# Where the first chunk of each activation lies: 64 bytes back, with a gap behind it

## The chip, the cores and the metric

The kernel runs on one core of a Trainium2 chip. Its time is the device time of one execution in microseconds; lower is better. One execution was also taken with the hardware profiler.

## The reference

Three transformer layers over 256 tokens of width 1024 (batch 1), in float32. Layer 0 is latent attention (low-rank queries and keys with rotary parts, 8 heads of 128), layer 1 is chunked band attention with a table of relative biases (16 heads of 64), layer 2 mixes block attention and stick-breaking attention (8 heads of 64 each) through sigmoid gates, with modulation from a conditioning vector. Layers 0 and 1 end in a gated feed-forward network of width 2816 (silu), layer 2 in one with a causal convolution of width 3 and gelu. Cut to what matters here:

```python
def swiglu(h, w_gate, w_up, w_down):
    return (jax.nn.silu(h @ w_gate) * (h @ w_up)) @ w_down
...
        x = x + rms_norm(y, attn_post_g[layer])
        h = rms_norm(x, ffn_pre_g[layer])
        f = swiglu(h, ffn_w_gate[layer], ffn_w_up[layer], ffn_w_down[layer])
        x = x + rms_norm(f, ffn_post_g[layer])
```

Nearly all the arithmetic is in such products of an activation with a weight matrix.

## The kernel before

Activations are kept transposed, as chunks of 128 features x 256 tokens: a tile such as hh has 8 chunks side by side, ph and pl (the hidden layer of a feed-forward network) have 22. The tensor engine multiplies in fp32r, and to keep the precision each operand is split in a high and a low part. hh and hl are the two parts of the normed input of a stage, qh and ql those of the input of layer 1's queries, ph and pl those of the hidden layer, cqh and cql those of layer 0's low-rank activations, oh and ol those of an attention's output. A product of one 128x128 weight tile with one chunk is three matmuls (`product`, L445 to L452): weight high by activation high (L448), weight high by activation low (L449), weight low by activation high (L450). Each has its own weight load, which runs beside the matmul ahead of it. The activation chunk is the moving operand (256 columns), the weight tile the stationary one. In `tokens` (L476 to L491) it is the other way round: the chunk is stationary and four weight tiles move, 512 columns.

Weights come in one stream of pieces of 16 tiles (1 MB). The sync engine loads them to four buffers s_raw, ScalarE copies each to a high part s_whi (L788), rounded to fp32r, and VectorE subtracts to get the low part s_wlo (L1175); there are three buffers of each. The names of the stream are those of the stages: wa, wuk, wuv, wuq and wo0 (attention 0), gu0 (gate and up) and dn0 (down), wkv_v, wkv_k, wq1 and wo1 (attention 1), gu1, dn1, win_v, win_k, win_q, win_g, wbr and wout (layer 2's mixing), up2 and dn2. Every engine has its program in a fixed order, and they meet by semaphores.

Three loops feed `product`. `lead` starts a stage as its chunks get ready: chunk by chunk, several outputs side by side. `tiles` is the bulk: for each output tile all chunks from 0 up (8 products for hh, 22 for ph), then the next output tile, without a pause so long as weights are there. `out_chunk` adds one chunk to all eight outputs. In the attention stages the products are mixed by `_mixed` with scores, transposes and values (L541, L552, L569), which are fp32 matmuls.

Tensors in SBUF are laid out in the order of their creation, each padded to 32 bytes per partition. `shift` makes a tensor of some bytes that nothing uses, to move what comes behind it. By the sizes in the code, s_raw, s_whi, s_wlo and xT all start at a multiple of 128 bytes. The 960 bytes of the first shift put hh and hl 64 bytes past such a multiple; after them 64 bytes bring yb and adacc back to one. The memory shared by the stages (the tensors made inside `ExitStack` scopes: cqh, cql, oh, ol, Q, K, V, S, PT, ph, pl, qh, ql and the biases) begins 64 bytes past a multiple, and as the sizes in it are multiples of 128, all of them start there. A chunk is 1024 bytes and a weight tile 512, so each chunk and each tile has the rest of its tensor.

Of the kernel before, what the change touches and what calls it, by code (L numbers as in the profile page):

```python
# [8 lines left out]
F32R = mybir.dt.float32r  # L9
# [4 lines left out]
T = 256  # L14
P = 128
D = 1024
FF = 2816
NF = FF // P
# [171 lines left out]
        return self.sem  # L190


class Once:


# [66 lines left out]
def build(nc, a):  # L262
    ctx = ExitStack()
    with ctx:
        def sb(name, shape, dt=F32, scope=ctx):
            return scope.enter_context(nc.sbuf_tensor("s_" + name, shape, dt))

        def shift(n, scope=ctx):

            shifts.append(sb(f"shift{len(shifts)}", [P, n // 4], F32, scope))  # L270
# [13 lines left out]
        whi = [sb(f"whi{i}", [P, PIECE * P], F32R) for i in range(SPLIT)]  # L284
        wlo = [sb(f"wlo{i}", [P, PIECE * P], F32R) for i in range(SPLIT)]
        xT = sb("xT", [P, 8, T])
        shift(960)
        hh = sb("hh", [P, 8, T], F32R)
        hl = sb("hl", [P, 8, T], F32R)
        shift(64)  # L290
        yb = sb("yb", [P, 8, T])
        adacc = sb("adacc", [P, 2048])
        cols = sb("cols", [P, NCOL])
# [18 lines left out]
        class Att:  # L312
            def __init__(self, scope, tag, nq, nk, out=None, probs=None):
                self.oh, self.ol = out or (sb("oh" + tag, [P, 8, T], F32R, scope), sb("ol" + tag, [P, 8, T], F32R, scope))
                self.Q, self.K = sb("Q" + tag, [P, nq, T], F32, scope), sb("K" + tag, [P, nk, T], F32, scope)
                self.V = sb("V" + tag, [P, 2, 1024], F32, scope)
                self.S = [sb(f"S{tag}{i}", [P, 2, 384], F32, scope) for i in range(2)]
                self.PT = [sb(f"PT{tag}0", [P, 2, 384], F32, scope),
                           sb(f"PT{tag}1", [P, 2, 384], F32, scope) if probs is None else probs]
# [6 lines left out]
        ph, pl = {}, {}  # L326
        for layer in range(3):
            with ExitStack() as scope:
                ph[layer] = sb(f"ph{layer}", [P, NF, T], F32R, scope)
                pl[layer] = sb(f"pl{layer}", [P, NF, T], F32R, scope)  # L330
        with ExitStack() as scope:
            A1 = Att(scope, "1", 8, 8, (hh, hl), yb[:, 0:3, :].rearrange("p a b -> p (a b)").rearrange("p (a b) -> p a b", a=2))
            qh, ql = sb("qh", [P, 8, T], F32R, scope), sb("ql", [P, 8, T], F32R, scope)
            bias1 = sb("bias1", [P, 16, T], F32, scope)
        with ExitStack() as scope:
            A2 = Att(scope, "2", 8, 8)
# [1491 lines left out]
```

## Time and profile before

| | us |
|---|---|
| median of 2 timed runs | 1086.36 |
| lowest and highest | 1084.51, 1088.21 |
| profiled execution, whole | 1089.53 |
| profiled execution, span from first to last instruction | 1087.6 |
| TensorE busy | 1006.9 (93%) |
| VectorE (DVE) busy | 722.6 (66%) |
| ScalarE (ACT) busy | 533.5 (49%) |
| GpSimd (POOL) busy | 32.1 (3%) |

The mean granted clock of TensorE was 0.955 of its full speed. PE is TensorE's matmuls, PEld its weight loads. Matmuls overlap in its pipeline: each is listed with a modelled end, so that the time from the start of one to the start of the next is shorter than the listed duration, and has to be read from start times, or from the count in a stretch in which the engine doesn't stop.

### The profile page before, as it was taken

How to read it: one execution, taken by the hardware profiler on the slowest of the kernel's cores; microseconds unless marked ns; L12 is line 12 of the kernel's file. 1: busy time of each engine (PE TensorE's matmuls, PEld its weight loads, DVE VectorE, ACT ScalarE, POOL GpSimd, SP SyncE). 2: the span in 40 equal slices, each digit the busy share in tenths (PEclk: the TensorE clock that was granted, in tenths of full speed). 3: DMA queues.
4: the chain of work that ended last, by engine and by line, in shares of the span. 5: the costliest groups of instructions: out<-in, count | busy, mean ns of one | idle time of the engine just before them, and what ended most of it. 6: DMA issues, size and time to landing. Idle time of an engine off the chain costs nothing.

```text
span 1087.6 us, 18728 instructions
## 1 busy us (share of the span) xinstructions
PE 1006.9 (93%) x7940; PEld 963.9 (89%) x7940; DVE 722.6 (66%) x1248; ACT 533.5 (49%) x806; POOL 32.1 (3%) x50
## 2 busy tenths in 40 slices
PE   5979899999997979989999998998889989999997
PEld 5958899999996978889999996897779979999996
DVE  5845587777649747579877776545443776888762
ACT  6615464444334536555444443446545456666641
POOL 0000000000004000000000002000120000000000
PEclk9959999999998989999999997999989999999999
DMA  7512356666743732338675873452324344545541
GB/s 262 219 62 78 117 191 235 233 222 249 270 158 160 298 116 80 119 126 313 237 273 192 334 265 155 155 193 79 116 78 155 135 176 156 184 176 187 191 155 39
DMA packets 27874, 194.17 MB, mean 179 GB/s; under 512 B 3088, under 2 KB 3344, under 8 KB 4880
## 3 DMA queue, kind: packets, MB, share of 16 engines
q1 hardware_dynamic: 27792, 192.99, 48.7%
q8 instruction: 62, 1.02, 0.4%
q14 instruction: 20, 0.16, 0.0%
HBM read 191.93 MB, written 1.05 MB: 177 GB/s over the span
## 4 chain that ended last, share of the span: by engine, by line
PE 67%; DVE 15%; ACT 13%; issue 3%; DMA 1%; POOL 0%; SPq 0%; DVEq 0%; ACTq 0%
PE bank L448 19%; PE bank L450 18%; PE bank L449 18%; ACT s_whi L788 6%; PE bank L541 2%; DVE s_wlo L1175 2%; DVE s_xT L1297 2%; DVE s_tmp L1618 2%; PE bank L487 2%; DVE s_tmp L1620 2%; PE bank L489 1%; PE bank L488 1%; PE bank L569 1%; DVE s_tmp L1293 1%; PE bank L552 1%
## 5 line engine op out<-in xcount | busy, mean ns | idle before, releaser
L1175 DVE TENSOR_TENSOR s_wlo<-s_raw,s_whi 128x512 fp32r<-128x512 f32 (+1 forms) x352 | 369.8, 1092 | 160.0 <-ACT s_whi L788 159.7
L448 PE MATMUL bank<-s_hh,s_whi 128*128 128x256 f32 x1560 | 447.1, 287 | 26.1 <-DVE s_wlo L1175 13.3
L449 PE MATMUL bank<-s_hl,s_whi 128*128 128x256 f32 x1560 | 441.0, 283 | 0.0
L450 PE MATMUL bank<-s_hh,s_wlo 128*128 128x256 f32 x1560 | 440.8, 283 | 0.0
L788 ACT ACTIVATE s_whi<-s_raw 128x1024 fp32r<-128x1024 f32 (+2 forms) x223 | 303.4, 1385 | 238.3 <-PE bank L450 222.7
L448 PEld LDWEIGHTS bank<-s_hh,s_whi 128*128 128x128 f32 x1560 | 299.3, 192 | 34.9 <-issue 16.1
L450 PEld LDWEIGHTS bank<-s_hh,s_wlo 128*128 128x128 f32 x1560 | 302.0, 194 | 0.0
L449 PEld LDWEIGHTS bank<-s_hl,s_whi 128*128 128x128 f32 x1560 | 300.0, 192 | 0.1
L448 PE MATMUL bank<-s_ph,s_whi 128*128 128x256 f32 x528 | 147.8, 280 | 0.6 <-DVE s_wlo L1175 0.6
L450 PE MATMUL bank<-s_ph,s_wlo 128*128 128x256 f32 x528 | 147.7, 280 | 0.0
L449 PE MATMUL bank<-s_pl,s_whi 128*128 128x256 f32 x528 | 147.7, 280 | 0.0
L450 PEld LDWEIGHTS bank<-s_ph,s_wlo 128*128 128x128 f32 x528 | 100.1, 190 | 0.0
L449 PEld LDWEIGHTS bank<-s_pl,s_whi 128*128 128x128 f32 x528 | 99.9, 189 | 0.0
L448 PEld LDWEIGHTS bank<-s_ph,s_whi 128*128 128x128 f32 x528 | 99.1, 188 | 0.8 <-DVE s_wlo L1175 0.8
L832 ACT ACTIVATE s_S<-s_S,s_small 128x128 f32<-128x128 f32 x64 | 28.3, 444 | 59.3 <-DVE s_small L1239 59.3
L1198 DVE SCALAR_TENSOR_TENSOR s_adacc<-s_raw,s_cact,s_adacc 128x2048 f32<-128x2048 f32 x21 | 49.3, 2345 | 0.0
L448 PE MATMUL bank<-s_oh,s_whi 128*128 128x256 f32 x128 | 37.4, 292 | 3.8 <-issue 2.7
L1411 DVE TENSOR_TENSOR s_tmp<-bank,s_R 128x256 f32<-128x256 f32 x44 | 18.5, 422 | 33.6 <-PE bank L450 33.5
L1618 DVE SCALAR_TENSOR_TENSOR s_tmp<-bank,s_cols,s_tmp 128x255 f32<-128x255 f32 (+1 forms) x44 | 21.2, 482 | 25.4 <-ACT s_tmp L1135 24.6
L541 PE MATMUL bank<-s_K,s_Q 64*128 64x128 f32 (+5 forms) x192 | 28.7, 394 | 10.1 <-DVE s_Q L1268 8.5
L487 PE MATMUL bank<-s_whi,s_hh 128*128 128x512 f32 x64 | 28.1, 438 | 8.9 <-DVE s_hl L1218 6.1
L449 PE MATMUL bank<-s_ol,s_whi 128*128 128x256 f32 x128 | 36.2, 282 | 0.0
(196 smaller groups left out, 1167.3 us busy)
## 6 DMA issues: line engine op xcount, KB each, us to landing
s_raw<-in_gu SPq DMA_DIRECT2D x44, 1024.0 KB, 4.8
s_raw<-in_dn SPq DMA_DIRECT2D x33, 1024.0 KB, 4.8
s_raw<-in_wada SPq DMA_DIRECT2D x24, 1024.0 KB, 5.2
s_raw<-in_up SPq DMA_DIRECT2D x22, 1024.0 KB, 4.8
s_raw<-in_wo SPq DMA_DIRECT2D x8, 1024.0 KB, 4.8
s_raw<-in_win_g SPq DMA_DIRECT2D x8, 1024.0 KB, 4.8
s_raw<-in_wkv_v SPq DMA_DIRECT2D x4, 1024.0 KB, 5.0
s_raw<-in_wkv_k SPq DMA_DIRECT2D x4, 1024.0 KB, 7.2
```

What stands on the lines that cost most here:

```text
L448: e.matmul(out, hi, xh[:, k, :], start=first, stop=False, skip_group_check=True)
L449: e.matmul(out, hi, xl[:, k, :], start=False, stop=False, skip_group_check=True)
L450: m = e.matmul(out, lo, xh[:, k, :], start=False, stop=last, skip_group_check=True)
L487: e.matmul(out, xh[:, k, xk], hi, start=k == 0, stop=False)
L541: m = e.matmul(pair_banks[a][:, cols_], x[:, blk * P:(blk + 1) * P], y[:, 0:rows], start=i == 0 and blk == 0, stop=last, skip_group_check= ...
L788: e.activation(whi[w % SPLIT][:, at], raw[p % RAW][:, at], ACT.Copy).then_inc(S.hi.tick((w, c0)), 1)
L832: m = e.activation(sc[:, at], sc[:, at], ACT.Exp, scale=scale, bias=w[:, 4 + i:5 + i], accum_out=w[:, 8 + i:9 + i])
L1175: e.tensor_tensor(wlo[s][:, at], raw[p % RAW][:, at], whi[s][:, at].bitcast(F32), ALU.subtract).then_inc(S.lo.tick((i, j), (i, "all")), 1)
L1198: m = e.scalar_tensor_tensor(out=adacc[:, :], in0=src, scalar=cact[:, kc:kc + 1], in1=adacc[:, :], op0=ALU.mult, op1=ALU.add)
L1297: e.tensor_tensor(xT[:, j, :], xT[:, j, :], u[:, :], ALU.add).then_inc(S.resid.tick((nxt, j), (name, j)), 1)
L1618: e.scalar_tensor_tensor(out=v[:, shift:T], in0=bank[:, 0:T - shift], scalar=col(name, n), in1=v[:, shift:T], op0=ALU.mult, op1=ALU.add)
L1620: m = e.scalar_tensor_tensor(out=g[:, shift:T], in0=bank[:, T:2 * T - shift], scalar=col(name, NF + n), in1=g[:, shift:T], op0=ALU.mult, o ...
```

## The change

The first chunk of hh, hl, ph, pl, qh and ql now starts at a multiple of 128 bytes, as the weight tiles do, and behind it is a gap of 64 bytes, so that all other chunks start 64 bytes past a multiple, as they did. To that end these six are made as flat tiles of their chunks and 32 elements more, in a class `Chunks` that finds chunk k at `k * T`, plus 16 elements from chunk 1 on; the two shifts around hh and hl go; and a shift of 64 bytes comes ahead of ph and pl and ahead of qh and ql. The tensors behind hh and hl move by 768 bytes, which leaves their rest by 128 as it was, and bias1, behind qh and ql, comes to a rest of 0 instead of 64. No instruction is added or removed.

```diff
+class Chunks:
+    def __init__(self, tile):
+        self.tile = tile
+
+    def __getitem__(self, key):
+        _, k, cols = key
+        k, one = (k.start, True) if isinstance(k, slice) else (k, False)
+        at = k * T + (16 if k else 0)
+        chunk = self.tile[:, at:at + T][:, cols]
+        return chunk.rearrange("p (a b) -> p a b", a=1) if one else chunk
...
         xT = sb("xT", [P, 8, T])
-        shift(960)
-        hh = sb("hh", [P, 8, T], F32R)
-        hl = sb("hl", [P, 8, T], F32R)
-        shift(64)
+        hh, hl = (Chunks(sb(name, [P, 8 * T + 32], F32R)) for name in ("hh", "hl"))
         yb = sb("yb", [P, 8, T])
...
             with ExitStack() as scope:
-                ph[layer] = sb(f"ph{layer}", [P, NF, T], F32R, scope)
-                pl[layer] = sb(f"pl{layer}", [P, NF, T], F32R, scope)
+                shift(64, scope)
+                ph[layer], pl[layer] = (Chunks(sb(f"{name}{layer}", [P, NF * T + 32], F32R, scope))
+                                        for name in ("ph", "pl"))
...
-            qh, ql = sb("qh", [P, 8, T], F32R, scope), sb("ql", [P, 8, T], F32R, scope)
+            shift(64, scope)
+            qh, ql = (Chunks(sb(name, [P, 8 * T + 32], F32R, scope)) for name in ("qh", "ql"))
             bias1 = sb("bias1", [P, 16, T], F32, scope)
```

## Rows read from the trace of the kernel before

**Rows 1.** The page: TensorE's totals, and the chain that ended last.

```profile
PE 1006.9 (93%) x7940; PEld 963.9 (89%) x7940; DVE 722.6 (66%) x1248; ACT 533.5 (49%) x806; POOL 32.1 (3%) x50
...
PE 67%; DVE 15%; ACT 13%; issue 3%; DMA 1%; POOL 0%; SPq 0%; DVEq 0%; ACTq 0%
PE bank L448 19%; PE bank L450 18%; PE bank L449 18%; ACT s_whi L788 6%; PE bank L541 2%; DVE s_wlo L1175 2%; DVE s_xT L1297 2%; DVE s_tmp L1618 2%; PE bank L487 2%; DVE s_tmp L1620 2%; PE bank L489 1%; PE bank L488 1%; PE bank L569 1%; DVE s_tmp L1293 1%; PE bank L552 1%
```

**Rows 2.** Stretches: start:end, length, busy us (instructions) by engine, clock, DMA share, GB/s.

```profile
146.00:255.00 109.00, 108.74 (x923) 108.77 (x924) 83.65 (x110) 52.24 (x65) 0.00 (x0) 1.00 0.68 246
255.00:320.00 65.00, 65.00 (x554) 65.00 (x554) 40.60 (x62) 27.50 (x33) 0.00 (x0) 1.00 0.60 219
...
455.00:570.00 115.00, 110.51 (x933) 109.36 (x934) 92.53 (x120) 59.21 (x74) 0.00 (x0) 0.97 0.61 222
570.00:600.00 30.00, 30.00 (x254) 30.00 (x254) 21.22 (x36) 12.92 (x18) 0.00 (x0) 0.99 0.57 213
600.00:656.00 56.00, 56.00 (x478) 56.00 (x477) 39.79 (x47) 23.05 (x23) 0.00 (x0) 1.00 0.73 277
...
690.00:735.00 45.00, 43.99 (x329) 40.61 (x327) 19.23 (x38) 20.77 (x37) 0.00 (x0) 1.00 0.54 193
...
895.00:942.00 47.00, 47.00 (x417) 47.00 (x416) 35.23 (x53) 30.07 (x40) 0.00 (x0) 1.00 0.45 157
942.00:1021.00 79.00, 78.98 (x672) 78.81 (x671) 64.57 (x99) 49.64 (x71) 0.00 (x0) 1.00 0.53 187
...
1034.00:1088.00 54.00, 45.78 (x392) 44.88 (x392) 23.66 (x25) 14.33 (x12) 0.00 (x0) 0.95 0.26 98
```

**Rows 3.** Stretches of TensorE's matmuls alone: busy us (count), clock, DMA share, GB/s.

```profile
150.00:250.00 100.00, 100.00 (x852) 1.00 0.68 248
...
500.00:550.00 50.00, 50.00 (x443) 1.00 0.75 279
```

**Rows 4.** Groups by line: count | busy us, mean ns | idle before, releasers.

```profile
L448 PE MATMUL bank<-s_hh,s_whi 128*128 128x256 f32 x1560 | 447.1, 287 | 26.1 <-DVE s_wlo L1175 13.3
...
L448 PE MATMUL bank<-s_ph,s_whi 128*128 128x256 f32 x528 | 147.8, 280 | 0.6 <-DVE s_wlo L1175 0.6
```

**Rows 5.** TensorE in order of time at two pauses: start us, length us.

```profile
942.42 0.28 PE L450 MATMUL bank<-s_hh,s_wlo 128*128 128x256 f32 x1
942.71 0.36 PE L448 MATMUL bank<-s_hh,s_whi 128*128 128x256 f32 x1
...
1033.12 0.28 PE L450 MATMUL bank<-s_ph,s_wlo 128*128 128x256 f32 x1
1033.97 0.39 PE L448 MATMUL bank<-s_ph,s_whi 128*128 128x256 f32 x1 [0.57 <-DVE s_wlo L1175]
```

**Rows 6.** Groups by line and shape: the values of layer 0's attention.

```profile
L569 PE MATMUL bank<-s_adacc,s_V 128*128 128x256 f32 x8 | 2.1, 378 | 0.0
L569 PE MATMUL bank<-s_PT,s_V 128*128 128x256 f32 x8 | 2.0, 378 | 0.0
```

**Rows 7.** The same view: products with 512 moving columns.

```profile
L487 PE MATMUL bank<-s_whi,s_hh 128*128 128x512 f32 x64 | 28.1, 438 | 8.9 <-DVE s_hl L1218 6.1 <-DVE s_hl L1512 2.8
...
L489 PE MATMUL bank<-s_whi,s_hl 128*128 128x512 f32 x64 | 27.0, 422 | 0.0
```

**Rows 8.** Weight loads of L449 alone in two stretches.

```profile
150.00:240.00 90.00, 47.76 (x256) 1.00 0.68 247
600.00:650.00 50.00, 27.22 (x142) 1.00 0.82 310
```

**Rows 9.** Weight loads of L450 alone in the same stretches.

```profile
150.00:240.00 90.00, 48.95 (x255) 1.00 0.68 247
600.00:650.00 50.00, 26.57 (x142) 1.00 0.82 310
```

**Rows 10.** Groups by line and shape: VectorE's write of hl.

```profile
L1218 DVE SCALAR_TENSOR_TENSOR s_hl<-s_xT,s_cols,s_hh 128x256 fp32r<-128x256 f32 x32 | 15.0, 479 | 8.9 <-ACT s_hh L891 8.3 <-ACT s_hh L955 0.5
```

## The prediction

> **What bounds the kernel now.** First the engines' totals and the chain that ended last: TensorE is busy for 93% of the span and holds 67% of the chain, nearly all of it in the three matmuls of `product` (L448 to L450) [rows 1]. So the question for any edit of addresses is what one of these matmuls takes. Next the stretches by stage, all engines side by side [rows 2]: in the long streams (146 to 320, 570 to 656, 895 to 1021 us) TensorE's busy time equals the stretch, while VectorE is busy for 62 to 82% of it and ScalarE for less. There every nanosecond of matmul spacing is a nanosecond of the kernel. The attention stages are left out of the sums: there the matmuls also wait for softmax and splits, and a faster one is not a shorter stage.
>
> The same rows show something that the groups by line hide, because a matmul's listed duration is modelled: divide a stretch by its count. The stretch 146 to 255 gives 109 us / 923 = 118.1 ns, 942 to 1021 gives 117.6 ns, but 895 to 942 gives 47 us / 417 = 112.7 ns [rows 2]. Two clean stretches with TensorE alone give 100 us / 852 = 117.4 ns and 50 us / 443 = 112.9 ns [rows 3]. Work, tiles and granted clock (1.00) are the same. So the stream of `product` runs at one of two levels, some 4.5 ns apart, and holds it for hundreds of matmuls. gu0 and dn0 ran at the slow one, most of gu1 at the fast one, the rest of gu1 and dn1 slow, up2 first fast, then slow. Each change sits at a pause: the fast stretch ends where L448 starts 0.29 us after the L450 before it (at 942.71), and the fast one behind it begins after the pause of 0.85 us at 1033.97 [rows 5].
>
> **The change part by part.** *Where things lie.* From the sizes in the code, every weight half and so every 512-byte weight tile starts at a multiple of 128 bytes; hh, hl, ph, pl, qh and ql start 64 bytes past one, and so does every 1024-byte chunk. The change leaves all chunks there except chunk 0 of these, which goes to the weights' own rest of 0. cqh, cql, oh and ol of the first and third attention, and K, Q, V, S and PT, keep their rest (the blocks ahead move by 768 bytes, six times 128; shift tensors are never touched). No instruction, wait, DMA or queue is added or removed. Only bias1 moves from rest 64 to 0 beside them.
>
> *How many matmuls see it.* hh is used by 1560 products of 8 chunks, so 195 are on chunk 0; ph by 528 of 22 chunks, so 24 [rows 4]; qh by 64 of 8, so 8. That is 227 products or 681 matmuls, each group of three once in 24 matmuls (hh) or 66 (ph). The 24 token products' chunk-0 matmuls in which hh or hl is stationary are left in that error.
>
> *What the new rest costs a matmul by itself.* No fp32r matmul of this trace pairs equal rests, so the price is bounded. The nearest row in kind of difference is PV (L569), which runs with probabilities at rest 64 (PT, V also 64) and at rest 0 (adacc): both 378 ns [rows 6]. By it the price is 0. The nearest in kind of matmul are the 512-column token products, where the same operands give 438 and 422 ns [rows 7]; 16 ns is the upper end, 681 x 16 = +10.9 us. Below nothing: a new relation could also be a better one; no row shows an fp32r matmul below the fast level, so I take one level step, 681 x -4.5 = -3.1 us, as that end. I take 0, because the step by 64 bytes shows nothing in L569 and the stream holds its level across all its chunk addresses; for a chunk that lands on the slow level, +3.1 us.
>
> *What it does to the levels.* This is the large term. The slow long streams hold 923 + 554 + 254 + 478 + 672 = 2881 matmuls; all of them fast would be 2881 x 4.5 = -13.0 us. The fast ones hold 933 + 417 + 392 + 329 = 2071; all of them slow would be +9.3 us [rows 2]. Would the new spot, every 24 matmuls, act like one of the pauses that pick a level? For: a level is lost and found by a slip of a few ns, and a different address could be one. Against: both levels occur with all addresses at one relation, and inside the slow level the pattern of three is not tied to an operand. Its long weight load (192 ns against 188) is that of L450 in one stream and of L449 in the other: L449's loads mean 47.76 us / 256 = 187 ns in 150 to 240 and 27.22 us / 142 = 192 ns in 600 to 650, and L450's 48.95 / 255 = 192 ns and 26.57 / 142 = 187 ns, although nothing differs between the two streams in where the weights lie within 128 bytes [rows 8, 9]. That looks like a rhythm between weight load and matmul that the engine keeps, not like a collision at an address.
>
> *What else.* The vector and scalar instructions that write chunk 0 are 128x256 ones, some 40 in all; L1218 takes 479 ns with its input at rest 0 and its outputs at 64 [rows 10], so even 20 ns each would be under 1 us, and they lie beside matmuls or before the first of a lead. Priced at nothing; without that cover it is still under 1 us. Would faster streams starve? The fast stretch 455 to 570 had 92.5 us of VectorE in 115 and 222 GB/s [rows 2], so what feeds it keeps up; a weight piece of 48 matmuls needs 5.4 us at the fast level. If all streams were fast, VectorE in 146 to 255 would be at 80%: not the next bound.
>
> *A rule against it.* The token products show a matmul of 512 columns that varies by 16 ns with its line, with a weight load of 128 columns beside it [rows 7]; that could be the two reads meeting. The Trainium skill, TensorE: Matmul & The Clock Gate, Step-by-step: what each phase is for, says that TensorE has two independent read ports, and that loading the next tile's weights takes no read bandwidth from the running matmul. By that rule the relation of the two addresses is worth nothing and the sum is 0; by the rows above it may be worth up to the ends given.
>
> **The rivals.** *Forecast, no relation between rest and level.* Levels are still drawn at the pauses, and tiny shifts may draw some long stream anew: gu0 with dn0, 923 + 554 matmuls, is worth 6.6 us. The profiled run took 1089.53 us (span 1087.6 and 1.9 around it), 3.2 us over the median of 1086.36, and the two timed runs are 3.7 us apart, as such draws would make them. Result 1086, from 1079 to 1093.
>
> *It works as a kick to the fast level.* Each first chunk throws the stream off the slow rhythm and the 21 or 63 matmuls behind it run fast: -13.0 + 3.1 for first chunks on the slow level, so 1086.4 - 9.9 = 1076; from 1070 (price of the new rest -3.1) to 1084 (+10.9). For it: pauses of 0.3 us flip levels. Against: leads, with chunk 0 only at their start, get no kick later.
>
> *It works as a brake (the slower side).* The first chunk throws the stream off the fast rhythm, in gu1, up2, dn2 and win_k. Its place is every chunk-0 product of `tiles`; it decides if the first 24 matmuls after a chunk-0 product are at 118 ns wherever the stream stood before. Price +9.3 + 3.1 = 1099; with 16 ns per matmul +20.2, so 1107. For it: the slow level holds more matmuls than the fast one, 2881 against 2071. Against: nothing ties it to an address.
>
> *Equal rests collide outright.* A first-chunk matmul loses 30 ns or more: 681 x 30 = +20 us, 1107, with the levels unchanged. Only a price beyond every row would do it.
>
> **How the numbers follow.** Chances: no relation 0.42, kick 0.30, brake 0.22, collision 0.06. The predicted time is the first one's, 1086. 2% of the median is 21.7 us, and that is about what a measurement of this kernel can tell from no change: below 1064.6 it would be faster, above 1108.1 slower. Every worked-out case lies between. The range reaches from 1070, the kick with the low price, to 1101, which holds most of the brake and none of the collision; some 0.15 is left out, most of it above. For over 2% slower I put 0.07 (brake with the full price, or collision beyond 30 ns), for over 2% faster 0.05 (a level below 112.9 ns that no row shows), for within 2% 0.88.
>
> **What the new profile would show.** Divide the same stretches by their counts. By the forecast both 113 and 118 ns appear, each over hundreds of matmuls, with no step every 24. By the kick gu0, dn0 and up2 all read 113 to 114 ns; by the brake gu1 and dn2 read 117 or more; by the collision the timeline shows three matmuls in 24 with a longer step. The granted clock, waits of TensorE for L1175 and L1218 and the times of VectorE's instructions should be as before. The prediction is wrong if TensorE's spacing in long streams leaves both levels, or if a stage outside these streams changes by over 3 us.

## The result, and the profile after

| | before | changed |
|---|---|---|
| median, us (lowest to highest, runs) | 1086.07 (1082.10 to 1095.27, 13) | 1095.91 (1091.26 to 1097.81, 14) |
| profiled execution, us | 1089.53 | 1094.06 |
| its span, us | 1087.6 | 1092.3 |
| its mean granted clock | 0.955 | 0.963 |

The changed kernel is slower by 0.8%: the ratio is 1.0081, with a 95% interval from 1.0058 to 1.0103. That is within the 2%, but it is no chance: the two kernels' runs hardly overlap. The profiled pair lies closer, at 4.5 us: that of before was 3.5 us over its median, that of the change 1.9 under it.

The page of the changed kernel has the same instructions and nearly the same busy times [rows 1]; only TensorE has more, 1010.6 against 1006.9 us, at a mean clock that was even a little higher.

```profile
PE 1010.6 (93%) x7940; PEld 968.5 (89%) x7940; DVE 722.3 (66%) x1248; ACT 533.1 (49%) x806; POOL 32.0 (3%) x50
...
PE 81%; DVE 8%; ACT 7%; issue 2%; DMA 1%; POOL 0%; SPq 0%; DVEq 0%; POOLq 0%; ACTq 0%
```

In the chain that ended last TensorE now has 81% of the span where it had 67%. The stretches by stage of the changed kernel, in the columns of [rows 2] (start:end, length, busy us and count of PE, PEld, DVE, ACT, POOL, then clock, DMA share, GB/s):

```profile
146.00:255.00 109.00, 109.00 (x930) 109.00 (x929) 83.88 (x113) 51.77 (x65) 0.00 (x0) 1.00 0.68 248
...
455.00:570.00 115.00, 110.87 (x911) 109.73 (x910) 92.14 (x119) 57.66 (x73) 0.00 (x0) 0.98 0.61 221
570.00:600.00 30.00, 30.00 (x251) 30.00 (x250) 20.51 (x35) 12.57 (x18) 0.00 (x0) 0.97 0.55 205
600.00:656.00 56.00, 56.00 (x478) 56.00 (x478) 40.00 (x48) 23.28 (x25) 0.00 (x0) 1.00 0.74 282
...
942.00:1021.00 79.00, 79.00 (x675) 79.00 (x674) 64.56 (x99) 49.67 (x70) 0.00 (x0) 1.00 0.53 187
```

What was slow before is as slow as it was: 109 us / 930 = 117.2 ns in gu0, 478 matmuls in 600 to 656 as before. What was fast is slow now: 455 to 570 holds 911 matmuls where it held 933. The matmuls alone show it best, here in gu0, gu1 and dn2 of the changed kernel; the last two were fast before:

```profile
150.00:250.00 100.00, 100.00 (x854) 1.00 0.67 243
500.00:550.00 50.00, 50.00 (x428) 1.00 0.72 268
1036.00:1066.00 30.00, 30.00 (x257) 1.00 0.37 141
```

The third of them in the kernel before:

```profile
1036.00:1066.00 30.00, 30.00 (x267) 1.00 0.34 135
```

50 us / 428 = 116.8 ns against 112.9 [rows 3], and 30 us / 257 = 116.7 against 112.4. The same can be counted from the start times of the 6996 fp32r matmuls with 256 columns. Take a step as fast where the median of the seven steps around it is under 115.3 ns: 2871 are fast in the profile of before, 248 in that of the change. In time, from the first start of a stage to the first of the next (for dn2, to the last matmul), gu1 grew from 129.03 to 131.96 us, up2 from 124.14 to 125.68, dn2 from 63.89 to 64.69. That is 5.3 us, where the span grew by 4.7; the rest of the program gave 0.6 back.

So the changed kernel has lost nearly all of the fast level. It did not lose it at chunk 0, where the gap is. Starts of L461 (the former L448) in the timeline of the changed kernel, over ten products in a row:

```profile
199.90 0.28 PE L461 MATMUL bank<-s_hh,s_whi 128*128 128x256 f32 x1
200.26 0.28 PE L461 MATMUL bank<-s_hh,s_whi 128*128 128x256 f32 x1
...
203.43 0.28 PE L461 MATMUL bank<-s_hh,s_whi 128*128 128x256 f32 x1
```

3.53 us for 30 matmuls are 117.7 ns each. The second of these products is on chunk 0. By the start times the ten take 0.35 or 0.36 us each, so there is no price at chunk 0 that repeats in every tile.

### The profile page after: what moved, and what is told of

Read it like the earlier page. It is cut to its first block, busy times and chain, and to the rows that moved or that the text cites. A ratio compares the mean times of both kernels' runs of the same rounds, so it can differ in the third digit from the quotient of the medians.

```text
span 1092.3 us, 18728 instructions
## 1 busy us (share of the span) xinstructions
PE 1010.6 (93%) x7940; PEld 968.5 (89%) x7940; DVE 722.3 (66%) x1248; ACT 533.1 (49%) x806; POOL 32.0 (3%) x50
## 4 chain that ended last, share of the span: by engine, by line
PE 81%; DVE 8%; ACT 7%; issue 2%; DMA 1%; POOL 0%; SPq 0%; DVEq 0%; POOLq 0%; ACTq 0%
PE bank L461 24%; PE bank L463 23%; PE bank L462 23%; PE bank L554 2%; ACT s_whi L801 2%; DVE s_xT L1310 2%; DVE s_wlo L1188 2%; PE bank L500 2%; PE bank L501 2%; PE bank L502 2%; PE bank L582 1%; PE bank L565 1%; ACT s_S L845 1%; PE bank L517 1%; DMA s_xT<-in_xT 1%
## 5 line engine op out<-in xcount | busy, mean ns | idle before, releaser
L461 PE MATMUL bank<-s_hh,s_whi 128*128 128x256 f32 x1560 | 448.9, 288 | 25.0 <-DVE s_wlo L1188 12.5
L463 PE MATMUL bank<-s_hh,s_wlo 128*128 128x256 f32 x1560 | 443.7, 284 | 0.0
L462 PE MATMUL bank<-s_hl,s_whi 128*128 128x256 f32 x1560 | 441.1, 283 | 0.0
L461 PEld LDWEIGHTS bank<-s_hh,s_whi 128*128 128x128 f32 x1560 | 299.1, 192 | 33.6 <-issue 15.7
L462 PEld LDWEIGHTS bank<-s_hl,s_whi 128*128 128x128 f32 x1560 | 300.5, 193 | 0.1
L463 PEld LDWEIGHTS bank<-s_hh,s_wlo 128*128 128x128 f32 x1560 | 299.1, 192 | 0.0
L463 PE MATMUL bank<-s_ph,s_wlo 128*128 128x256 f32 x528 | 148.7, 282 | 0.0
L461 PE MATMUL bank<-s_ph,s_whi 128*128 128x256 f32 x528 | 148.3, 281 | 0.0
L462 PE MATMUL bank<-s_pl,s_whi 128*128 128x256 f32 x528 | 147.3, 279 | 0.0
L462 PEld LDWEIGHTS bank<-s_pl,s_whi 128*128 128x128 f32 x528 | 99.8, 189 | 0.0
L463 PEld LDWEIGHTS bank<-s_ph,s_wlo 128*128 128x128 f32 x528 | 99.1, 188 | 0.0
L461 PEld LDWEIGHTS bank<-s_ph,s_whi 128*128 128x128 f32 x528 | 99.1, 188 | 0.0
L461 PE MATMUL bank<-s_oh,s_whi 128*128 128x256 f32 x128 | 37.5, 293 | 3.8 <-issue 2.7
L462 PE MATMUL bank<-s_ol,s_whi 128*128 128x256 f32 x128 | 36.2, 283 | 0.0
```

The costliest lines, as they stand in the source:

```text
L461: e.matmul(out, hi, xh[:, k, :], start=first, stop=False, skip_group_check=True)
L462: e.matmul(out, hi, xl[:, k, :], start=False, stop=False, skip_group_check=True)
L463: m = e.matmul(out, lo, xh[:, k, :], start=False, stop=last, skip_group_check=True)
```

## The experiments

All of them move addresses and nothing else. What counted in the end is where a chunk starts within 256 bytes, not within 128, so each kernel is told by that: the distance is the start of an activation's chunk less the start of a weight tile, modulo 256. In the kernel before it is 192 for the high and the low part. (The numbers in the labels are not these distances: e10_eq0, for one, has distance 128.) "C/R" means chunk 0 at C and the rest at R. The column "count" is the number of matmuls in 150 to 250 us, in gu0 (some 852 is the slow level, 885 the fast one), in one profile of each kernel. Ratios are to runs of the kernel before that were taken beside those of the experiment on the same chip; their medians were 1082.15 to 1087.04 us, so medians of different rows should be compared by their ratios.

| | distance, high | low | median us (range, runs) | ratio, 95% | count |
|---|---|---|---|---|---|
| before | 192 | 192 | 1086.07 (1082.10 to 1095.27, 13) | | 852 |
| changed | 0/64 | 128/192 | 1095.91 (1091.26 to 1097.81, 14) | 1.0081, 1.0058 to 1.0103 | 854 |
| e1_all64 | 64 | 192 | 1096.67 (1092.21 to 1099.17, 8) | 1.0105, 1.0069 to 1.0140 | 851 |
| e2_all0 | 0 | 128 | 1095.10 (1090.91 to 1097.06, 10) | 1.0090, 1.0060 to 1.0120 | 859 |
| e3_first64_rest0 | 64/128 | 192/0 | 1101.59 (1100.79 to 1102.01, 4) | 1.0150, 1.0094 to 1.0207 | 845 |
| e4_first32 | 32/64 (ph, qh as low) | 160/192 (pl, ql as high) | 1095.85 (1093.08 to 1097.38, 7) | 1.0098, 1.0058 to 1.0137 | 852 |
| e5_low128 | 192 | 64 | 1096.29 (1091.82 to 1097.76, 6) | 1.0091, 1.0051 to 1.0130 | 851 |
| e6_both128 | 64 | 64 | 1095.42 (1085.71 to 1099.51, 4) | 1.0114, 1.0056 to 1.0172 | 885 |
| e7_gap_same | 128/192 | 128/192 | 1084.02 (1082.68 to 1085.34, 10) | 0.9988, 0.9964 to 1.0012 | 867 |
| e8_eq128 | 0 | 0 | 1106.87 (1105.77 to 1110.10, 4) | 1.0212, 1.0163 to 1.0260 | 836 |
| e9_pad256 | 0/64 | 0/64 | 1100.50 (1098.96 to 1103.74, 6) | 1.0171, 1.0147 to 1.0194 | 846 |
| e10_eq0 | 128 | 128 | 1103.03 (1100.43 to 1107.34, 4) | 1.0194, 1.0163 to 1.0226 | 845 |
| e11_eq224 | 96 | 96 | 1109.32 (1108.56 to 1110.30, 4) | 1.0249, 1.0222 to 1.0276 | 836 |
| e12_p_gap | 192; ph, pl 128/192 | as high | 1083.36 (1077.54 to 1090.02, 12) | 0.9996, 0.9967 to 1.0026 | 885 |
| e13_low_gap | 192 | 128/192 | 1083.60 (1081.32 to 1085.46, 10) | 1.0004, 0.9978 to 1.0030 | 879 |
| e14_high_gap | 128/192 | 192 | 1083.46 (1079.16 to 1087.91, 10) | 1.0011, 0.9982 to 1.0040 | 874 |
| e15_gap128 | 64/192 | 64/192 | 1087.84 (1079.23 to 1097.16, 10) | 1.0014, 0.9977 to 1.0050 | 852 |
| e16_gap32 | 160/192 | 160/192 | 1083.48 (1079.78 to 1085.22, 10) | 0.9995, 0.9964 to 1.0026 | 879 |
| e17_pad256_at128 | 128/192 | 128/192 | 1082.98 (1080.88 to 1086.88, 12) | 0.9997, 0.9969 to 1.0025 | 868 |
| e18_low_gap32 | 192 | 160/192 | 1083.23 (1077.25 to 1086.20, 12) | 0.9969, 0.9937 to 1.0001 | 881 |

### Is it the gap?

In all experiments the six tensors are flat tiles read through `Chunks`, which in most of them takes the gap in bytes as a second argument. By itself that moves no address, and it doesn't cost the fast level: e12_p_gap has hh and hl so at their old places, and its gu0 is fast (885). The edits are cut to hh and hl where the others go alike.

The first four keep the padding of 32 elements and move or drop the gap. e1_all64 has no gap at all: by 128 bytes every chunk lies as in the kernel before. (Here, in e3_first64_rest0, e4_first32 and e17_pad256_at128, what lies behind hl moves by 128 bytes within 256 too, oh, ol, cqh and cql among it. e5_low128 does without that move and comes out alike.) The edit against the changed kernel:

```diff
-        at = k * T + (16 if k else 0)
+        at = k * T
...
+        shift(64)
         hh, hl = (Chunks(sb(name, [P, 8 * T + 32], F32R)) for name in ("hh", "hl"))
+        shift(64)
...
-            shift(64, scope)
             qh, ql = (Chunks(sb(name, [P, 8 * T + 32], F32R, scope)) for name in ("qh", "ql"))
```

> The new layout (flat tiles, everything behind hh and hl moved) but no gap: every chunk rests 64 bytes past the weights. Theory 'brake' (a change of the rest between products throws the stream onto the slow level): no change of rest is left, so both levels return, some thousands of matmuls at 113 ns, time 1080 to 1092. Rival 'placement' (it is the move of hh, hl and all behind them by some hundred bytes, not the gap): slow nearly everywhere, 1092 to 1098 as with the change.

It took 1096.67 us, as the changed kernel does. The slow level is there in every long stream; matmuls alone in e1_all64:

```profile
150.00:250.00 100.00, 100.00 (x851) 1.00 0.67 245
500.00:550.00 50.00, 50.00 (x427) 1.00 0.72 266
```

So the gap isn't needed for the loss. The next three are told against the changed kernel too: e2_all0 drops the gap and leaves all chunks at the weights' rest by 128; e3_first64_rest0 turns the change round; e4_first32 sets chunk 0 32 bytes from either.

```diff
 # e2_all0
-        at = k * T + (16 if k else 0)
+        at = k * T
 # e3_first64_rest0
+        shift(64)
         hh, hl = (Chunks(sb(name, [P, 8 * T + 32], F32R)) for name in ("hh", "hl"))
...
-                shift(64, scope)
 # e4_first32
-        at = k * T + (16 if k else 0)
+        at = k * T + (8 if k else 0)
...
+        shift(32)
         hh, hl = (Chunks(sb(name, [P, 8 * T + 32], F32R)) for name in ("hh", "hl"))
...
-                shift(64, scope)
+                shift(96, scope)
```

> The changed kernel without its gap: every chunk of hh, hl, ph, pl, qh and ql rests as the weights do. 'Brake': no change of rest either, both levels, 1080 to 1092. Rival 'rest 0 is slow' (it is the equal rest that puts the stream on the slow level, and the few chunks at it suffice): slow everywhere with no steps at chunk 0, 1095 to 1100. If equal rests collide outright, all products step at over 120 ns and the time is over 1110.

> The mirror of the change: chunk 0 rests 64 past the weights, the others as the weights do. 'Brake': the rest changes as often as in the changed kernel, so slow everywhere, 1093 to 1098, with uneven steps in the first products of each output tile. 'Rest 0 is slow': slow as well, but then all-0 is slow too. A third theory, 'the return to 64 is the brake', would show fast streams here, under 1086.

> Chunk 0 rests 32 past the weights, the others 64, a step of half the size. 'Brake' with any step: slow everywhere, 1093 to 1098. If the brake needs a step of 64 bytes: both levels, 1080 to 1092. If a smaller step kicks the other way, fast everywhere, 1070 to 1078.

e2_all0 and e4_first32 take as long as the changed kernel, 1095.10 and 1095.85, though e2_all0 has a level of its own in gu0 and dn0: 116.7 ns a matmul, and 117.8 in gu1 and dn1 (means of steps from the start times). e3_first64_rest0 is worse, 1101.59. Whatever chunk 0 did, all four were slow. What they share is the padding: 32 elements are 128 bytes, so the low part of each pair lies 128 bytes further by 256 than the high one. Before, both parts lay alike.

### Is it the padding?

e5_low128 is the kernel before, without padding or gap, in which only the low parts move by 128 bytes. e6_both128 moves both. (Here and in the kernels built on before further on, the shift behind hl keeps what follows at its old place by 256.)

```diff
 # e5_low128 (pl and ql likewise)
-        shift(960)
+        shift(704)
-        hh = sb("hh", [P, 8, T], F32R)
-        hl = sb("hl", [P, 8, T], F32R)
-        shift(64)
+        hh = Chunks(sb('hh', [P, 8 * T + 0], F32R), 0)
+        shift(128)
+        hl = Chunks(sb('hl', [P, 8 * T + 0], F32R), 0)
+        shift(192)
 # e6_both128: the shifts alone (ph and qh: shift(128) ahead)
-        shift(960)
+        shift(832)
...
-        shift(64)
+        shift(192)
```

> The kernel before with one thing changed: the low parts hl, pl and ql lie 128 bytes further from their high parts, so all chunks still rest 64 past the weights by 128, but high and low differ by 128 within 256. (The 32 elements behind each tile do just that in the changed kernel and in all four runs so far.) Theory 'parts apart' (the fast level needs high and low part at the same rest by 256): slow everywhere, 1093 to 1098. Rival 'distance to the weights by 256' : hh keeps its place and only hl moves, so a mean of levels, or no change, 1080 to 1090.

> The kernel before with high and low parts both 128 bytes further: equal to each other by 256, but with another rest by 256 against the weights (64 past them where they were 192). 'Parts apart': both levels again, 1080 to 1092. Rival 'distance to the weights by 256': slow everywhere, 1093 to 1098.

e5_low128 took 1096.29 us, 1.0091 times before, and its matmuls alone are slow in the same stretches:

```profile
150.00:250.00 100.00, 100.00 (x851) 1.00 0.67 245
500.00:550.00 50.00, 50.00 (x426) 1.00 0.73 266
```

So one 128-byte move of the low parts is enough for the whole loss, without the gap. e6_both128, with the parts alike again, has both levels again in one profile:

```profile
150.00:250.00 100.00, 100.00 (x885) 1.00 0.71 255
...
600.00:650.00 50.00, 50.00 (x427) 1.00 0.67 256
```

The profile is that of its fastest run, 1085.71 us. The other three took 1094.12 to 1099.51, where the slow kernels lie, and the ratio's interval is above 1. So distance 64 allows the fast level, but it may make it rarer; four runs don't settle that. In e5_low128 the low parts lie at 64, in the changed kernel and e1_all64 the high ones. How much of the loss is due to the parts lying apart, and how much to one of them lying at 64, is therefore not shown; that the step of 128 bytes does it is.

### What the gap does with the parts alike

e7_gap_same is the gap of 64 bytes with both parts alike by 256, chunk 0 at distance 128. e9_pad256 is the changed kernel with the padding doubled, which makes the parts alike too, but with chunk 0 at distance 0.

```diff
 # e7_gap_same, against the kernel before (ph, pl, qh, ql: shift(192) ahead of each)
-        shift(960)
-        hh = sb("hh", [P, 8, T], F32R)
-        hl = sb("hl", [P, 8, T], F32R)
+        shift(640)
+        hh = Chunks(sb('hh', [P, 8 * T + 16], F32R), 64)
+        shift(192)
+        hl = Chunks(sb('hl', [P, 8 * T + 16], F32R), 64)
         shift(64)
 # e9_pad256, against the changed kernel; ph, pl, qh, ql likewise
-        hh, hl = (Chunks(sb(name, [P, 8 * T + 32], F32R)) for name in ("hh", "hl"))
+        hh, hl = (Chunks(sb(name, [P, 8 * T + 64], F32R)) for name in ("hh", "hl"))
```

> The gap of the change without its padding: chunk 0 of high and low 64 bytes back, at the weights' rest by 128, the others where they were, and both parts equal by 256. 'Parts apart': the gap alone costs nothing lasting; fast streams return somewhere, 1075 to 1091. Rival 'brake' (each change of the rest at chunk 0 throws the stream onto the slow level): slow everywhere, 1093 to 1098, so that gap and padding would each do it alone.

> The changed kernel with one number changed: 64 elements more behind each tile instead of 32, so that high and low part lie a multiple of 256 bytes apart. 'Parts apart': the changed kernel's loss is gone; behind the disturbed first products of each output tile the stream steps at 113 ns again, time 1080 to 1088. Rival (the loss is the gap at just this place, chunk 0 at the weights' own rest by 256): 1092 to 1098 as with the change.

e7_gap_same shows the kick that the prediction had as a rival. Starts of L468 (product's first matmul) in its timeline; 200.32 is a chunk 0, 203.10 the next tile's:

```profile
200.32 0.28 PE L468 MATMUL bank<-s_hh,s_whi 128*128 128x256 f32 x1
200.69 0.28 PE L468 MATMUL bank<-s_hh,s_whi 128*128 128x256 f32 x1
201.04 0.29 PE L468 MATMUL bank<-s_hh,s_whi 128*128 128x256 f32 x1
201.40 0.28 PE L468 MATMUL bank<-s_hh,s_whi 128*128 128x256 f32 x1
...
203.10 0.28 PE L468 MATMUL bank<-s_hh,s_whi 128*128 128x256 f32 x1
```

The first nine matmuls take 1.08 us, 120.0 ns each, the other fifteen 1.70 us, 113.3 ns each. The stream comes to the fast level in every tile of gu0, dn0, gu1 and dn1 in this profile, and pays for it in the first three products: 2.78 us / 24 = 115.8 ns on the mean. The kernel before has stages at 117.8 and stages at 113.3; its mean over many runs comes out nearly the same, the ratio being 0.9988. What does differ is the spread: ten runs within 2.7 us, against 12.4 for the 15 of before beside them.

e9_pad256 gets no kick. Its chunk 0 is at 202.28, the next one at 205.13:

```profile
202.28 0.29 PE L461 MATMUL bank<-s_hh,s_whi 128*128 128x256 f32 x1
202.65 0.28 PE L461 MATMUL bank<-s_hh,s_whi 128*128 128x256 f32 x1
...
205.13 0.29 PE L461 MATMUL bank<-s_hh,s_whi 128*128 128x256 f32 x1
```

Its first three matmuls take 0.37 us, 123 ns each, and the 21 behind them 2.48 us, 118.1 ns each: all slow, plus a price at chunk 0. So the parts alike aren't enough. It also says something of the changed kernel: with its padding put right, it would be no faster, since the gap with chunk 0 at distance 0 and the others at 64 is slow by itself. Padding and place would each do it alone. e17_pad256_at128 has one line more, which puts chunk 0 at 128 and all others at 192, as in e7_gap_same (and moves what lies behind by 128 bytes).

```diff
 # against e9_pad256
+        shift(128)
         hh, hl = (Chunks(sb(name, [P, 8 * T + 64], F32R)) for name in ("hh", "hl"))
```

> e9 with one line more: a shift of 128 bytes ahead of hh, so that chunk 0 of all six lies 128 past the weights by 256 and the others 192, as in e7. If the distance to the weights by 256 decides which way the first chunk kicks: 113 ns behind the first products, 1080 to 1087. If something else of e9's layout made it slow (places of the tensors behind): 1096 to 1102.

1082.98 us, ratio 0.9997 where e9_pad256 has 1.0171: the one line takes back the 1.7%, and 868 matmuls in 150 to 250 are e7_gap_same's count within one. As e7_gap_same has the old places behind, those play no part. The line moves chunk 0 from 0 to 128 and the others from 64 to 192 at once; which of the two moves counts was not tried by itself.

### One distance for all chunks

e8_eq128, e10_eq0 and e11_eq224 have no gap and the parts alike, at distance 0, 128 and 96.

```diff
 # e8_eq128; e10_eq0: 896 and 128; e11_eq224: 864 and 160
-        shift(960)
+        shift(768)
...
-        shift(64)
+        shift(256)
```

> The kernel before with every chunk of both parts at the weights' own rest by 256, no gap. 'Parts apart': both levels, 1075 to 1092. 'Rest 0 is slow': slow everywhere, 1093 to 1100, or above if equal rests collide.

> The kernel before with every chunk of both parts 128 past the weights by 256, no gap. If only the rest by 128 mattered for the steady level this is the kernel with all at the weights' own rest again: one level at 120 ns, 1104 to 1110. If the rest by 256 matters: another level, at best all at 113 ns, 1070 to 1076.

> The kernel before with every chunk of both parts 96 past the weights by 256. If the levels depend on the distance in steps of 64 bytes: as before, both levels, 1080 to 1092. If each 32 bytes count: a level of its own between 113 and 120 ns, 1070 to 1107.

By their medians all three are slower than anything else here. e8_eq128's timeline shows one product every 0.36 us for as long as one looks, that is 120.0 ns for a matmul:

```profile
199.47 0.28 PE L466 MATMUL bank<-s_hh,s_whi 128*128 128x256 f32 x1
199.83 0.28 PE L466 MATMUL bank<-s_hh,s_whi 128*128 128x256 f32 x1
200.19 0.28 PE L466 MATMUL bank<-s_hh,s_whi 128*128 128x256 f32 x1
...
203.07 0.28 PE L466 MATMUL bank<-s_hh,s_whi 128*128 128x256 f32 x1
```

Neither e8_eq128 nor e11_eq224 shows a fast stretch (836 in 150 to 250, 419 in 500 to 550 in both). e10_eq0 lies between, 845 and 423, which is 118.7 ns a step on the mean by the start times. Of the steady distances tried with the parts alike, only 64 and 192 showed the two levels.

### Where a kick might be had for less

The price of e7_gap_same is nine longer matmuls in each tile. e12_p_gap kicks only in ph and pl, where a tile is 66 matmuls; e13_low_gap and e14_high_gap kick in one part only; e15_gap128 and e16_gap32 change the gap's size; e18_low_gap32 has 32 bytes in the low parts only. Each is e7_gap_same with other sizes:

```diff
 # e13_low_gap, against e7_gap_same; e14_high_gap: the gap in hh instead
-        shift(640)
-        hh = Chunks(sb('hh', [P, 8 * T + 16], F32R), 64)
+        shift(704)
+        hh = Chunks(sb("hh", [P, 8 * T + 0], F32R), 0)
 # e15_gap128: gap 128, shifts 576 and 128; e16_gap32: gap 32, shifts 672 and 224
 # e18_low_gap32: e13_low_gap with gap 32, second shift 224
 # e12_p_gap: hh, hl, qh, ql as before
```

> The gap with both parts equal by 256, on ph and pl alone; hh and hl as before. If the first chunk's other rest kicks a stream to the fast level, dn0, dn1 and dn2 run at 113 ns but for the first three products in 22, and the stages on hh draw their level as before: 1078 to 1088. If the kick is none: as before, 1080 to 1092, with dn0 or dn1 wholly at 118 ns.

> e7 with the gap on the low parts alone: chunk 0 of hl, pl and ql is 128 past the weights by 256, all else 192. If any first chunk at another rest kicks to the fast level: most matmuls at 113 ns with only one matmul of three disturbed, 1074 to 1082. If high and low part must be alike within a product (theory 'parts apart' also for one chunk): a kick to the slow level, 1092 to 1098.

> e7 with the gap on the high parts alone (two matmuls of three at chunk 0). Any first chunk kicks fast: 1076 to 1084. Parts must be alike: slow, 1092 to 1098. If the kick is of the high part, this is fast and the low gap is not.

> e7 with a gap of 128 bytes: chunk 0 of both parts 64 past the weights by 256, the others 192. Both rests hold both levels when steady (the kernel before, e6). If any step kicks fast: 1078 to 1086. If only the place 128 past the weights does: both levels as drawn, 1080 to 1092. If the step itself is a brake as in e9: 1095 to 1102.

> e7 with a gap of 32 bytes: chunk 0 of both parts 160 past the weights by 256, the others 192. If half a step suffices to kick fast and disturbs the first products less: 1072 to 1082. If not: both levels, 1080 to 1092; as a brake 1092 to 1100.

> The kernel before with a gap of 32 bytes behind chunk 0 of the low parts alone (chunk 0 at 160 past the weights by 256, all else 192). If the kick adds up from parts as in e13 and step as in e16: the mean step of gu0 and gu1 falls to 113.3 to 114 ns, time 1076 to 1083, faster than the kernel before by 0 to 0.6%. If the disturbance is too small to kick: both levels as drawn, 1078 to 1092.

e13_low_gap's tile is cheaper, as its timeline shows from chunk 0 to chunk 0:

```profile
199.84 0.28 PE L466 MATMUL bank<-s_hh,s_whi 128*128 128x256 f32 x1
...
200.54 0.28 PE L466 MATMUL bank<-s_hh,s_whi 128*128 128x256 f32 x1
...
202.58 0.28 PE L466 MATMUL bank<-s_hh,s_whi 128*128 128x256 f32 x1
```

Six matmuls take 0.70 us (116.7 ns), the other 18 take 2.04 (113.3), 114.2 on the mean. 150 to 250 holds 879 matmuls, 500 to 550 holds 440, both near the fast level. And yet ten runs have the median 1083.60, a ratio of 1.0004. e14_high_gap, e16_gap32 and e12_p_gap come out the same; in e12_p_gap 600 to 650, a stretch of dn1 that is slow in before, holds 441. e15_gap128, with chunk 0 at distance 64, kicks nothing: in its profile gu0 is slow and 600 to 650 fast, and its runs spread over 18 us (those of before beside it over 14). e18_low_gap32 is nearest to a gain, 0.9969, and its interval touches 1 (1.0001). Matmuls alone in e18_low_gap32:

```profile
150.00:250.00 100.00, 100.00 (x881) 1.00 0.69 253
500.00:550.00 50.00, 50.00 (x442) 1.00 0.71 255
```

No version is shown to beat the kernel before. Three things speak to why. First, every kicked version pays in each tile, and before on the fast level doesn't: its fastest run beside e13_low_gap, e14_high_gap and e16_gap32 took 1076.35 us, theirs 1079.16 at the least. The kick takes away slow draws. (e12_p_gap and e18_low_gap32, with low prices, reached 1077.54 and 1077.25, a us under the fastest run of before beside them.)

Second, up2 gives nothing back. In its stretch 950 to 1000 no kernel of this document holds more than 431 matmuls, whatever its distances; e13_low_gap has this line where before has 427:

```profile
950.00:1000.00 50.00, 50.00 (x428) 1.00 0.53 186
```

Here the pace is that of ScalarE and VectorE, which evict the outputs and split the next piece of weights in turns, each waiting for the other. A round of ScalarE in the kernel before:

```profile
970.75 0.54 ACT L1131 ACTIVATE s_tmp<-bank,s_cols 128x256 f32<-128x256 f32 x1
...
973.59 0.42 ACT L1138 ACTIVATE s_tmp<-s_tmp 128x256 f32<-128x256 f32 x1 [1.85 <-DVE s_tmp L1620]
...
974.58 1.90 ACT L788 ACTIVATE s_whi<-s_raw 128x2048 fp32r<-128x2048 f32 x1
...
976.39 0.55 ACT L1131 ACTIVATE s_tmp<-bank,s_cols 128x256 f32<-128x256 f32 x1
```

and in e13_low_gap:

```profile
962.47 0.54 ACT L1149 ACTIVATE s_tmp<-bank,s_cols 128x256 f32<-128x256 f32 x1
...
968.12 0.55 ACT L1149 ACTIVATE s_tmp<-bank,s_cols 128x256 f32<-128x256 f32 x1
```

Both rounds are some 5.65 us long. TensorE doesn't set them, for in e8_eq128, where 48 matmuls take 48 x 120.0 ns = 5.76 us, the round is as long:

```profile
974.83 0.54 ACT L1149 ACTIVATE s_tmp<-bank,s_cols 128x256 f32<-128x256 f32 x1
...
980.47 0.55 ACT L1149 ACTIVATE s_tmp<-bank,s_cols 128x256 f32<-128x256 f32 x1
```

Each round brings one piece, 48 matmuls: 117.7 ns for one. At 113.3 ns they need 5.44 us, so a faster stream waits for its weights. e13_low_gap's matmuls do: one starts at 962.48 and the next, the first of a piece, at 962.66, after VectorE has ended the piece's low halves at 962.51 (L1193, 2.29 us from 960.22); after that pause its steps are slow until the next chunk 0. From its first start to dn2's, up2 took 125.1 us in e13_low_gap and 124.1 in before.

Third, the clock. In e13_low_gap, gu1 has a stretch with the granted clock down that is longer than before's:

```profile
540.00:560.00 20.00, 20.00 (x166) 0.92 0.70 246
560.00:575.00 15.00, 15.00 (x118) 0.88 0.33 126
```

against this in the kernel before:

```profile
550.00:570.00 20.00, 20.00 (x168) 0.93 0.66 234
570.00:597.00 27.00, 27.00 (x228) 0.99 0.52 192
```

15 us / 118 = 127 ns is a mean of steps of some 114 ns and, at the lower of the clock's two levels, some 213. By the shares, the clock was at the lower level for about 7 us in e13_low_gap (2 x (0.08 x 20 + 0.12 x 15)) and 3 us in before. In both, TensorE had been busy without a pause ahead of it (500 to 550 in full). From its first start to dn1's e13_low_gap's gu1 took 130.5 us, before's 129.0, although its 500 to 550 is nearly as fast as before's (440 matmuls, 443). In e14_high_gap's profile the clock stayed up there, and its gu1 took 127.7 us:

```profile
560.00:575.00 15.00, 15.00 (x133) 1.00 0.47 169
```

So the kick does not always meet a lower clock. How far up2 and the clock together account for the medians is argued from one profile of each; what lowers the clock was not tried.

## Why the prediction was wrong

The forecast was 1086, no change, and the kernel took 1095.9. The range held it and the chance for within 2% was well placed; the mechanism was neither the forecast's nor that of a rival.

- *The step that failed: "Where things lie".* It compared every start by 128 bytes only, and by that view nothing but chunk 0 moved. The same sizes in the code say that the low parts had moved by 128 bytes against the high parts and against the weights, for all chunks and not for one in eight: 32 elements of padding where the gap needs 16. e1_all64 and e5_low128 show that this is enough for the whole loss, 1096.67 and 1096.29 us. The gap is not innocent either: e9_pad256, with the padding put right, is at 1.0171. The prediction even noted that the two streams it compared didn't differ "within 128 bytes", and didn't ask about 256.
- *"No relation between rest and level" (0.42) is refuted.* Steady distances give 113.3 or 117.8 ns (192, 64), 118.7 (128) and 120.0 (0, 96), where work and clock are the same. The argument against such a relation, that the pattern of three moves from L449 to L450 at one and the same address relation [rows 8, 9], showed only that within the slow level the pattern isn't tied to an operand. It doesn't follow that the level isn't.
- *The brake (0.22) has a number that fits and the wrong mechanism.* Its term, 2071 matmuls by 4.5 ns = 9.3 us on 1086.4, gives 1095.7, and the fast stretches did become slow. That the number fits is in part luck: between the two profiles gu1, up2 and dn2 lost 5.3 us, where 933, 417 and 392 matmuls by 4.5 ns are 7.8; the medians lie 9.8 apart, the profiled run of before having been 3.5 over its median. And its place was to be chunk 0's product, and with the gap gone (e1_all64) the level is just as slow. Its price of +3.1 for chunk 0 isn't there either: the nine steps around chunk 0 in the changed kernel take 117 ns each on the mean.
- *The kick (0.30) is a real mechanism*, but of another kernel. It works with the parts alike and chunk 0 at 128 or 160 (e7_gap_same, e16_gap32, e17_pad256_at128), and its gain of 13 us was counted against a price of 3.1. The prices measured, worked out over the 227 chunk-0 products (an estimate), are 9 x 6.7 ns x 227 = 13.7 us in e7_gap_same and 6 x 3.4 ns x 227 = 4.6 us in e13_low_gap. Of the gain, 672 x 4.5 = 3.0 us in up2 did not come: "would faster streams starve?" was answered from 146 to 255, and in 942 to 1021 the round of ScalarE and VectorE lets a piece through only every 5.65 us.
- *The price of equal rests*, taken as 0 by L569's 378 ns at both rests [rows 6], was mis-sized. That row is an fp32 matmul; the fp32r ones of e8_eq128 lose 120.0 - 113.3 = 6.7 ns against the fast level in every step. It is still within the bound of 16 ns that came from [rows 7]. The collision of 30 ns or more showed nowhere.
- *The Trainium skill*, TensorE: Matmul & The Clock Gate, Step-by-step: what each phase is for, was quoted for two independent read ports, and the prediction drew from it that the relation of the two addresses would be worth nothing. Here the measurement differs: e8_eq128 and e7_gap_same differ in nothing but starts in SBUF, and a step takes 120.0 ns in the one and 113.3 in the bulk of the other.
- *Right:* VectorE's instructions kept their times (L1218, now L1231, 479 ns as in [rows 10]), TensorE's wait for the low halves is 12.5 us where [rows 4] have 13.3 and 0.6, and, by the start times, no stage outside the long streams changed by over 3 us.

```profile
L1231 DVE SCALAR_TENSOR_TENSOR s_hl<-s_xT,s_cols,s_hh 128x256 fp32r<-128x256 f32 x32 | 15.0, 479 | 9.3 <-ACT s_hh L904 8.7 <-ACT s_hh L968 0.5
```

What stays open: how the engine comes to two rhythms at one distance; why the parts apart by 128 bytes have only slow ones (distances of 192 and 64 each have both when the parts are alike), and how often the fast one comes at 64; whether bits above 256 matter, which no kernel here varied by itself; and how much of the gain that e13_low_gap's tiles at 114.2 ns promise goes to up2 and how much to the clock.

## What to carry to other kernels

When an edit moves tensors, work out every start by several powers of two, 128 and 256 at least, for every operand that meets another, and look first at what the padding moves, not at what the edit is about. Where TensorE fills a stretch, divide it by its count of matmuls: a shift of 128 bytes in one operand moved a 1.1 ms kernel by 0.9% and the worst placement by 2.5%, with no new wait, and with means in the groups by line that moved by 3 ns at most (L448 with hh: 287 ns before, 288 in the changed kernel, 290 in e8_eq128). Before counting on a faster stream, look for a round of other engines that already takes as long. A kernel whose streams draw one of two levels needs ten or more runs on each side, and a profile of each stretch, before a fraction of a per cent is believed.

## What the runs showed of the hardware

- A step between fp32r matmuls of 256 columns, each with its own weight load, takes 113.3 to 120.0 ns on the mean at full clock, and where the moving operand starts against the weights within 256 bytes bears on which (113.3 in the bulk of e7_gap_same's tiles, 117.8 in e1_all64, 120.0 in e8_eq128).
- At distance 192 or 64 with both parts alike the stream holds 113.3 or 117.8 ns for hundreds of matmuls (before, e6_both128). At 0, 96 and 128 it showed one level: 120.0, 120.0 and 118.7 (e8_eq128, e11_eq224, e10_eq0). With the parts 128 bytes apart it showed no fast one in the long streams: 117.8 at 192 and 64 (e5_low128, e1_all64), 116.7 or 117.8 at 0 and 128 (e2_all0).
- Three matmuls in 24 at distance 128, or only the one of them that reads the low part, throw the stream onto the fast level for the other 15 to 18 (e7_gap_same, e13_low_gap); the same three at distance 64 or 0, with the others at 192 or 64, do not (e15_gap128, e9_pad256).
- In the slow level of e1_all64 the longest of the three weight loads is that of L462 in both streams looked at (150 to 240 and 600 to 650), 189 ns against 187 for L463. The weight loads of the two lines in the first:

```profile
150.00:240.00 90.00, 48.20 (x255) 1.00 0.67 244
```

```profile
150.00:240.00 90.00, 47.76 (x255) 1.00 0.67 244
```

In the kernel before it was L450's in one stream and L449's in the other [rows 8, 9]. Two streams of one kernel are too few to say that the rhythm is tied to an operand where the parts lie apart.
